# A streaming encoder layer on one core: another order of the steps of its opening

### Which function is being tuned?

```python
def _layer(x, conv_buf, lru_h, ssm_re, ssm_im, p):
    h = _rmsnorm(x, p['norm_mix'])
    z = jnp.einsum('btd,de->bte', h, p['w_in'])                       # 1024 -> 3 * 512
    xl, gl, us = z[..., :LRU_W], z[..., LRU_W:2 * LRU_W], z[..., 2 * LRU_W:]
    xc, new_conv = _causal_conv(xl, conv_buf, p['conv_w'], p['conv_b'])
    hl, new_lru = _rglru(xc, lru_h, ...)                              # gates, then a scan over time
    y_lru = hl * gelu(gl)
    ys, new_re, new_im = _s5(us, ssm_re, ssm_im, ...)                 # 32 groups, 64 complex states, a scan over time
    g = gelu(ys)
    y_ssm = g * sigmoid(einsum('bte,ef->btf', g, p['ssm_w_glu']) + p['ssm_b_glu'])
    mix = concatenate([_rmsnorm(y_lru, ...), _rmsnorm(y_ssm, ...)])
    x = x + einsum('bte,ed->btd', mix, p['w_out'])
    h2 = _rmsnorm(x, p['norm_ffn'])
    return x + einsum('btf,fd->btd', silu(h2 @ w_gate) * (h2 @ w_up), p['w_down']), ...   # 1024 -> 2816 -> 1024
```

### Which lines change?

The list `FIRST` keeps its 231 steps and gets another order; no operation, size or buffer is changed. The order of TensorE's own products stays nearly the same: `ck` 2 goes ahead of the norm of block 1, `ga` 0 ahead of `gl` 2, and `s5` 1 ahead of `xl` 2. On the other engines more moves: the softplus step `pl` goes from behind `xe` 1 to ahead of it, `cv` 1 ahead of `ge` 2, `fv` 1 ahead of `ft` 0, `s5` 1 ahead of `ld` 0, and `xe` 3 and `gg` 3 go later. In the last quarter, the loads `gld` 0 and `gld` 1 go ahead of the stores `gst` 1 and `gst` 3, and `gld` 3 goes behind `s5` 17. Where block 1's products are taken out of their banks (`ue`, `xe`, `ge`, `gg`) moves by a few steps, and its rows of `x` are loaded later.

```diff
-FIRST = [
...
-  ('vs', 3), ('xe', 1), ('pl', 0), ('gg', 1), ('fv', 0), ('ft', 0), ('xl', 1), ('zst', 1, 1), ('zst', 2, 1), ('ft', 1), ('fv', 1), ('zl', 1), ('ft', 2), ('ge', 2), ('gl', 2), ('fy', 0), ('ga', 0), ('gg', 2), ('cv', 1), ('s5', 0), ('bx', 0), ('bx', 1), ('lb', 0), ('ga', 1), ('fv', 2), ('la', 0), ('zst', 3, 1), ('mv', 0), ('lc', 0), ('xe', 2), ('ld', 0), ('xl', 2), ('gg', 3), ('zl', 2), ('s5', 1), ('gl', 3), ('cv', 2), ('ld', 1), ('xl', 3), ('ga', 2), ('xe', 3), ('ge', 3), ('s5', 2), ('s5', 3), ('cv', 3),
...
-  ('s5', 7), ('xe', 0, 1), ('lc', 1), ('lb', 1), ('gl', 1, 1), ('ge', 1, 1), ('s5', 8), ('s5', 9), ('ld', 2), ('gst', 1), ('s5', 10), ('s5', 11), ('ld', 3), ('xl', 1, 1), ('gg', 0, 1), ('s5', 12), ('s5', 13), ('gst', 2), ('xe', 1, 1), ('nls', 0), ('xl', 2, 1), ('wc', 0), ('nls', 1), ('s5', 14), ('s5', 15), ('gg', 1, 1), ('xe', 2, 1), ('gs', 0), ('gld', 0), ('xl', 3, 1), ('wc', 1), ('nl', 0), ('xe', 3, 1), ('s5', 16), ('gst', 3), ('gld', 1), ('gld', 2), ('gld', 3), ('s5', 17), ('ml', 0),
...
+FIRST = [
...
+  ('bt', 2), ('fv', 0), ('bt', 3), ('fv', 1), ('ft', 0), ('vs', 2), ('ge', 1), ('ue', 2, 1), ('ue', 3, 1), ('pl', 0), ('ft', 1), ('zst', 1, 1), ('vs', 3), ('xe', 1), ('xl', 1), ('zst', 2, 1), ('zl', 1), ('cv', 1), ('ft', 2), ('gg', 1), ('tt', 3), ('ga', 0), ('ge', 2), ('gl', 2), ('gg', 2), ('s5', 0), ('bx', 0), ('bx', 1), ('lb', 0), ('ga', 1), ('mv', 0), ('zst', 3, 1), ('fv', 2), ('la', 0), ('lc', 0), ('xe', 2), ('s5', 1), ('ld', 0), ('xl', 2), ('cv', 2), ('fy', 0), ('gl', 3), ('ld', 1), ('xl', 3), ('ga', 2), ('zl', 2), ('ge', 3), ('s5', 2), ('s5', 3), ('xe', 3), ('cv', 3),
...
+  ('xe', 0, 1), ('s5', 7), ('lb', 1), ('gst', 0), ('gl', 1, 1), ('lc', 1), ('ge', 1, 1), ('s5', 8), ('gg', 0, 1), ('gld', 0), ('s5', 9), ('gst', 1), ('ld', 2), ('s5', 10), ('s5', 11), ('xl', 1, 1), ('ld', 3), ('s5', 12), ('s5', 13), ('gs', 0), ('gst', 2), ('xl', 2, 1), ('nls', 0), ('xe', 1, 1), ('wc', 0), ('xe', 2, 1), ('nls', 1), ('s5', 14), ('s5', 15), ('wc', 1), ('xl', 3, 1), ('nl', 0), ('gld', 1), ('xe', 3, 1), ('gg', 1, 1), ('s5', 16), ('gst', 3), ('gld', 2), ('s5', 17), ('gld', 3), ('ml', 0),
...
```

More of the change, by code:

```diff
@@ L97 @@
 X_LOAD = 14
-FIRST = [('x', 0), ('pa', 0), ('sq1', 0), ('h1', 0), ('sq1', 1), ('xr', 0, 1), ('sq1', 2), ('pq', 0), ('pb', 0), ('sq1', 3), ('h1', 1), ('tb', 0), ('h1', 2), ('n1', 0), ('h1', 3), ('sq1', 0, 1), ('h1', 0, 1), ('tb', 1), ('us', 0), ('us', 1), ('ts', 0), ('sq1', 1, 1), ('ue', 0), ('tr', 0), ('tt', 0), ('pc', 0), ('c1', 0), ('h1', 1, 1), ('ue', 1), ('us', 2), ('us', 3), ('ck', 0), ('zst', 0), ('ue', 2), ('cs', 0), ('sq1', 2, 1), ('sq1', 3, 1), ('ue', 3), ('tb', 2), ('c1', 1), ('zst', 1), ('h1', 2, 1), ('cs', 1), ('zst', 2), ('h1', 3, 1), ('zst', 3), ('ts', 1), ('xl', 0), ('ck', 1), ('xe', 0), ('tr', 1), ('ks', 0), ('ks', 1), ('c1', 2), ('ge', 0), ('ts', 2), ('c1', 3), ('gl', 0), ('tb', 3), ('cs', 2), ('n1', 0, 1), ('ck', 2), ('ue', 0, 1), ('tt', 1), ('ck', 3), ('bm', 0), ('cs', 3), ('ks', 2), ('us', 0, 1), ('ue', 1, 1), ('bm', 1), ('zst', 0, 1), ('tr', 2), ('tt', 2), ('gg', 0), ('ks', 3), ('us', 1, 1), ('bt', 0), ('zl', 0), ('us', 2, 1), ('bm', 2), ('bt', 1), ('kt', 0), ('vs', 0), ('bm', 3), ('ts', 3), ('cv', 0), ('gl', 1), ('us', 3, 1), ('bt', 2), ('vs', 1), ('tr', 3), ('bt', 3), ('tt', 3), ('vs', 2), ('ge', 1), ('ue', 2, 1), ('ue', 3, 1), ('vs', 3), ('xe', 1), ('pl', 0), ('gg', 1), ('fv', 0), ('ft', 0), ('xl', 1), ('zst', 1, 1), ('zst', 2, 1), ('ft', 1), ('fv', 1), ('zl', 1), ('ft', 2), ('ge', 2), ('gl', 2), ('fy', 0), ('ga', 0), ('gg', 2), ('cv', 1), ('s5', 0), ('bx', 0), ('bx', 1), ('lb', 0), ('ga', 1), ('fv', 2), ('la', 0), ('zst', 3, 1), ('mv', 0), ('lc', 0), ('xe', 2), ('ld', 0), ('xl', 2), ('gg', 3), ('zl', 2), ('s5', 1), ('gl', 3), ('cv', 2), ('ld', 1), ('xl', 3), ('ga', 2), ('xe', 3), ('ge', 3), ('s5', 2), ('s5', 3), ('cv', 3), ('gl', 0, 1), ('s5', 4), ('zl', 3), ('s5', 5), ('ga', 3), ('xl', 0, 1), ('ge', 0, 1), ('gst', 0), ('bx', 2), ('bx', 3), ('s5', 6), ('la', 1), ('s5', 7), ('xe', 0, 1), ('lc', 1), ('lb', 1), ('gl', 1, 1), ('ge', 1, 1), ('s5', 8), ('s5', 9), ('ld', 2), ('gst', 1), ('s5', 10), ('s5', 11), ('ld', 3), ('xl', 1, 1), ('gg', 0, 1), ('s5', 12), ('s5', 13), ('gst', 2), ('xe', 1, 1), ('nls', 0), ('xl', 2, 1), ('wc', 0), ('nls', 1), ('s5', 14), ('s5', 15), ('gg', 1, 1), ('xe', 2, 1), ('gs', 0), ('gld', 0), ('xl', 3, 1), ('wc', 1), ('nl', 0), ('xe', 3, 1), ('s5', 16), ('gst', 3), ('gld', 1), ('gld', 2), ('gld', 3), ('s5', 17), ('ml', 0), ('wc', 2), ('wc', 3), ('gs', 1), ('gs', 2), ('gl', 2, 1), ('gs', 3), ('wc', 4), ('ml', 1), ('glu', 0), ('glu', 1), ('wc', 5), ('oa', 0), ('ge', 2, 1), ('ns', 0), ('x', 0, 1), ('oa', 1), ('ms', 0), ('ms', 1), ('oa', 2), ('oa', 3), ('gg', 2, 1), ('out', 0), ('out', 1), ('out', 2), ('out', 3), ('out', 4), ('out', 5), ('out', 6), ('h2', 0), ('out', 7), ('gl', 3, 1), ('gg', 3, 1), ('ge', 3, 1), ('h2', 1), ('h2', 2), ('sq2', 0)]
@@ new lines @@
+FIRST = [('x', 0), ('pa', 0), ('sq1', 0), ('h1', 0), ('sq1', 1), ('xr', 0, 1), ('sq1', 2), ('pq', 0), ('pb', 0), ('sq1', 3), ('h1', 1), ('tb', 0), ('h1', 2), ('n1', 0), ('h1', 3), ('sq1', 0, 1), ('h1', 0, 1), ('tb', 1), ('us', 0), ('us', 1), ('ts', 0), ('sq1', 1, 1), ('ue', 0), ('tr', 0), ('tt', 0), ('pc', 0), ('c1', 0), ('h1', 1, 1), ('ue', 1), ('cs', 0), ('us', 2), ('zst', 0), ('c1', 1), ('us', 3), ('ue', 2), ('ck', 0), ('sq1', 2, 1), ('zst', 1), ('ue', 3), ('sq1', 3, 1), ('h1', 2, 1), ('xl', 0), ('zst', 2), ('cs', 1), ('zst', 3), ('tb', 2), ('tr', 1), ('ts', 1), ('ks', 0), ('ck', 1), ('ks', 1), ('c1', 2), ('ge', 0), ('xe', 0), ('c1', 3), ('gl', 0), ('tb', 3), ('ck', 2), ('ts', 2), ('cs', 2), ('n1', 0, 1), ('bm', 0), ('ue', 0, 1), ('ks', 2), ('tt', 1), ('ck', 3), ('h1', 3, 1), ('zst', 0, 1), ('gg', 0), ('ue', 1, 1), ('tr', 2), ('us', 0, 1), ('bm', 1), ('cs', 3), ('zl', 0), ('ks', 3), ('us', 1, 1), ('bt', 0), ('us', 2, 1), ('tt', 2), ('bm', 2), ('vs', 0), ('bt', 1), ('ts', 3), ('kt', 0), ('bm', 3), ('cv', 0), ('gl', 1), ('vs', 1), ('us', 3, 1), ('tr', 3), ('bt', 2), ('fv', 0), ('bt', 3), ('fv', 1), ('ft', 0), ('vs', 2), ('ge', 1), ('ue', 2, 1), ('ue', 3, 1), ('pl', 0), ('ft', 1), ('zst', 1, 1), ('vs', 3), ('xe', 1), ('xl', 1), ('zst', 2, 1), ('zl', 1), ('cv', 1), ('ft', 2), ('gg', 1), ('tt', 3), ('ga', 0), ('ge', 2), ('gl', 2), ('gg', 2), ('s5', 0), ('bx', 0), ('bx', 1), ('lb', 0), ('ga', 1), ('mv', 0), ('zst', 3, 1), ('fv', 2), ('la', 0), ('lc', 0), ('xe', 2), ('s5', 1), ('ld', 0), ('xl', 2), ('cv', 2), ('fy', 0), ('gl', 3), ('ld', 1), ('xl', 3), ('ga', 2), ('zl', 2), ('ge', 3), ('s5', 2), ('s5', 3), ('xe', 3), ('cv', 3), ('gl', 0, 1), ('zl', 3), ('s5', 4), ('s5', 5), ('ga', 3), ('ge', 0, 1), ('bx', 2), ('xl', 0, 1), ('bx', 3), ('gg', 3), ('s5', 6), ('la', 1), ('xe', 0, 1), ('s5', 7), ('lb', 1), ('gst', 0), ('gl', 1, 1), ('lc', 1), ('ge', 1, 1), ('s5', 8), ('gg', 0, 1), ('gld', 0), ('s5', 9), ('gst', 1), ('ld', 2), ('s5', 10), ('s5', 11), ('xl', 1, 1), ('ld', 3), ('s5', 12), ('s5', 13), ('gs', 0), ('gst', 2), ('xl', 2, 1), ('nls', 0), ('xe', 1, 1), ('wc', 0), ('xe', 2, 1), ('nls', 1), ('s5', 14), ('s5', 15), ('wc', 1), ('xl', 3, 1), ('nl', 0), ('gld', 1), ('xe', 3, 1), ('gg', 1, 1), ('s5', 16), ('gst', 3), ('gld', 2), ('s5', 17), ('gld', 3), ('ml', 0), ('wc', 2), ('wc', 3), ('gs', 1), ('gs', 2), ('gl', 2, 1), ('gs', 3), ('wc', 4), ('ml', 1), ('glu', 0), ('glu', 1), ('wc', 5), ('oa', 0), ('ge', 2, 1), ('ns', 0), ('oa', 1), ('gg', 2, 1), ('ms', 0), ('oa', 2), ('oa', 3), ('ms', 1), ('out', 0), ('out', 1), ('out', 2), ('out', 3), ('out', 4), ('out', 5), ('x', 0, 1), ('out', 6), ('out', 7), ('h2', 0), ('gl', 3, 1), ('gg', 3, 1), ('ge', 3, 1), ('h2', 1), ('h2', 2), ('sq2', 0)]
```

### What does the profiler show before the change?

How to read it: one execution, slowest core, us unless ns; L and a number is a source line. 1 busy time by engine, 2 the same in 40 slices (tenths; PEclk the granted TensorE clock), 3 DMA queues, 4 the chain that set the end, 5 groups by cost and what they waited for, 6 DMA issues and landing times.

```text
span 2209.7 us, 29016 instructions
## 1 busy us (share of the span) xinstructions
PE 2155.4 (98%) x11206; PEld 2046.4 (93%) x11206; DVE 1499.8 (68%) x2314; ACT 1052.1 (48%) x1412; POOL 383.1 (17%) x381
## 2 busy tenths in 40 slices
PE   7997999999999999999999999999999999999997
PEld 4555899999999999999999999999999999999996
DVE  8688565878567568985666567566668885664444
ACT  5353532656444465654434555444456464432322
POOL 6234111011221103421100001111003411100001
PEclk9998999999999999999999999999999999999998
DMA  8896433343345345744353333335346633343331
GB/s 254 247 281 189 136 115 115 115 119 118 106 157 179 104 151 183 226 144 124 115 178 121 107 119 117 124 115 177 130 136 169 163 119 106 120 154 119 118 121 61
DMA packets 200552, 317.67 MB, mean 144 GB/s; under 512 B 97184, under 2 KB 131616, under 8 KB 200160
## 3 DMA queue, kind: packets, MB, share of 16 engines
q1 hardware_dynamic: 200288, 315.58, 46.6%
q0 software_dynamic: 128, 0.23, 0.0%
HBM read 287.07 MB, written 29.08 MB: 143 GB/s over the span
## 4 chain that ended last, share of the span: by engine, by line
PE 85%; DVE 7%; ACT 3%; POOL 1%; DMA 1%; issue 1%; SPq 1%; POOLq 0%; DVEq 0%; ACTq 0%
PE acc L1098 26%; PE acc L1100 25%; PE acc L1099 25%; PE acc L1194 5%; DVE w_hl L1313 1%; PE acc L1206 1%; DVE act_hl L1313 1%; POOL tmp L758 1%; DVE x_acc L1313 1%; DVE rstd L1439 1%; PE acc L1228 1%; PE acc L1218 1%; PE acc L1219 1%; DMA zs<-g_dram 1%; ACT act_hl L1067 1%
## 5 line engine op out<-in xcount | busy, mean ns | idle before, releaser
L1098 PE MATMUL acc<-act_hl,w_hl 128*128 128x416 f32 x2448 | 866.5, 354 | 13.0 <-DVE act_hl L1313 6.1
L1099 PE MATMUL acc<-act_hl,w_hl 128*128 128x416 f32 x2448 | 854.0, 349 | 0.0
L1100 PE MATMUL acc<-act_hl,w_hl 128*128 128x416 f32 x2448 | 853.9, 349 | 0.0
L1313 DVE TENSOR_TENSOR w_hl<-w_raw,w_hl 128x1024 fp32r<-128x1024 f32 x416 | 519.1, 1261 | 60.1 <-ACT w_hl L859 59.4
L1098 PEld LDWEIGHTS acc<-act_hl,w_hl 128*128 128x128 f32 x2448 | 460.5, 188 | 23.9 <-DVE act_hl L1313 9.1
L859 ACT ACTIVATE w_hl<-w_raw 128x1024 fp32r<-128x1024 f32 x416 | 431.1, 1051 | 75.2 <-DMA w_raw<-in_w_ffn 62.0
L1099 PEld LDWEIGHTS acc<-act_hl,w_hl 128*128 128x128 f32 x2448 | 461.3, 188 | 2.3 <-issue 1.9
L1100 PEld LDWEIGHTS acc<-act_hl,w_hl 128*128 128x128 f32 x2448 | 460.6, 188 | 1.4
L1313 DVE TENSOR_TENSOR x_acc<-x_acc,acc 128x416 f32<-128x416 f32 x480 | 265.7, 583 | 162.2 <-PE acc L1100 158.2
L758 POOL TENSOR_TENSOR tmp<-tmp 128x416 f32<-128x416 f32 x117 | 150.2, 1283 | 1101.7 <-ACT tmp L870 850.5
L1098 PE MATMUL acc<-ff_hl,w_hl 128*128 128x416 f32 x880 | 312.0, 355 | 4.2 <-issue 3.0
(11 more groups left out here) (200 smaller groups left out, 1854.9 us busy)
## 6 DMA issues: line engine op xcount, KB each, us to landing
w_raw<-in_w_ffn SPq DMA_DIRECT2D x330, 512.0 KB, 3.7
w_raw<-in_w_in SPq DMA_DIRECT2D x60, 512.0 KB, 3.7
w_raw<-in_w_out SPq DMA_DIRECT2D x40, 512.0 KB, 3.3
s5y<-y_dram SPq DMA_DIRECT2D x48, 256.0 KB, 4.5
x_acc<-in_x SPq DMA_DIRECT2D x4, 1664.0 KB, 8.0
out_y<-x_acc SPq DMA_DIRECT2D x8, 832.0 KB, 6.2
s5v<-v_dram SPq DMA_DIRECT2D x48, 128.0 KB, 4.2
w_raw<-in_w_glu SPq DMA_DIRECT2D x10, 512.0 KB, 3.7
```

Source lines behind the costliest of these rows:

```text
L1098: pe.matmul(out, w(0), x(0), start=first, stop=False)
L1099: pe.matmul(out, w(0), x(1), start=False, stop=False)
L1100: return pe.matmul(out, w(1), x(0), start=False, stop=last)
L1313: return v.tensor_tensor(out, x, y, op)
```

### How fast was the old version?

| | before |
|---|---|
| median of 3 runs, us | 2210.96 (2208.62 to 2211.41) |
| the profiled execution's own time, us | 2211.54 |
| its span in the profile, us | 2209.7 |
| TensorE busy, us (share of the span) | 2155.4 (98%) |
| VectorE busy, us | 1499.8 (68%) |
| ScalarE busy, us | 1052.1 (48%) |
| GpSimd busy, us | 383.1 (17%) |
| mean granted clock of TensorE | 0.992 |

### What was expected?

TensorE, 98% busy, sets the time over the whole span, so only the opening can give back, where VectorE binds from 125 to 200 us. 2.4 + 0.9 = 3.3 us, from 2210.96 to 2207.7 us, range 2201 to 2213.

### What happened to the run time?

Change in run time: +0.25%.

| | before | after |
|---|---|---|
| median, us | 2211.11 (2208.62 to 2213.38, 8 runs) | 2216.85 (2215.06 to 2218.6, 8 runs) |
| ratio to before, 95% interval | | 1.0025 (1.0016 to 1.0034) |
| span of the profiled execution, us | 2209.7 | 2216.4 |

What follows compares the result with a forecast made beforehand.

Steps and rivals of the forecast that it cites:

- VectorE binds from 125 to 200 us, with idle time ahead of it: Opening: VectorE is busy 70.5 of 75 us from 125 to 200 us, and idles 10.5 us between 100 and 125 us.
- The softplus, moved into a wait, lets half of its 4.7 us, 2.4 us, reach the S5 steps: Opening: softplus moves into VectorE's 6.35 us wait for block 0's second product; convolution and gates follow at about 105 us.
- 2.4 us, as what reaches the S5 steps: Opening: half of 4.7 us counted, because the first S5 product stays behind another projection on TensorE.
- the 3.3 us of the sum: Whole forecast gain: 2.4 us reaching the S5 steps plus 0.9 us from the last quarter.
- 0.9 us from the last quarter: Opening's end: second quarter's rows load ahead of the last stores; gated product waited 4.90 us for them; 0.9 us counted.
- The strongest other way, 2217.5 us from loads waiting inside the sync queue: Loads waiting for stores hold up two S5 steps, about 9.8 us less 3.3 us won; slower was given 0.15.

### Why was the prediction wrong?

The forecast was 2207.7 us, in 2201 to 2213; the change took 2216.85 us, 0.25% slower than before (1.0016 to 1.0034).

**The main cause.** The change moves steps on every engine, and on one of them, the sync queue that issues loads and stores one behind the other, it puts waits ahead of ready work. TensorE then waits 8.02 us for a load ahead of the third of the 16 steps of the S5 part. Four moved steps that only this queue runs make the outcome:

- A store that needs a result of GpSimd (`ks` 2) was put ahead of 12 table stores (`tt` 1) that were ready at 58 us; the queue stands 12.0 us for it. The next 12 table stores (`tt` 2) were put behind two weight loads and go out at 85.25 us instead of 74.21; with `ks` 2 alone put back these weight loads still hold them until 83.95 us, waiting for TensorE to free a buffer.
- The first loads of the S5 part's second product (`fy` 0), and one for its first product (`fv` 2), were put behind loads of later S5 steps and a copy.

Together the first `s5y` loads go out at 133.76 us instead of 119.80. With all four steps moved back to about their old places, and the rest of the change kept, the kernel took 2207.02 us (0.9975 of before, 0.9965 to 0.9984). With each kernel taken against the kernel before run beside it, the whole change loses 5.7 us and the rest of it alone gains 5.0, so these four steps cost about 10.7. With only the two stores moved back it took 2211.05 us (0.9999, 0.9990 to 1.0008), so the stores account for about 6.0 us and the S5 loads, taken in that order, for the other 4.8. With the one store moved in the old kernel and nothing else it took 2216.03 us (1.0022, 1.0012 to 1.0031). The parts do not add up one by one: with that store alone moved back in the changed kernel the time was only 1.1 us lower, because the weight loads then held the queue, and with the `s5y` loads alone moved back 1.5 us, because the load behind them was then the late one. Neither of these two small gains is clear of noise (ratios 1.0021 and 1.0019, with intervals that overlap that of the change, 1.0025).

A fifth entry stands late as well: the last 12 table stores (`tt` 3) went from 97.46 to 116.82 us, just ahead of the late loads. It kept its new place in the run that took 2207.02 us, so that place alone does not make the loss; whether putting it back alone would mend some of it was not tried.

The start of the third S5 step on TensorE goes with the time, but for one kernel, where the wait moved into the step:

| kernel | third S5 step starts, us | median, us |
|---|---|---|
| before | 135.19 | 2211.11 |
| old, last quarter's new order alone | 135.85 | 2211.08 |
| old, with the one store moved | 139.80 | 2216.03 |
| changed | 139.61 | 2216.85 |
| changed, that store moved back | 138.78 | 2215.75 |
| changed, first `s5y` loads moved back | 131.99, then 6.42 us of waiting inside the step | 2215.4 |
| changed, both stores moved back | 135.37 | 2211.05 |
| changed, both stores and the S5 loads moved back | 131.37 | 2207.02 |

Point by point:

- *VectorE binds from 125 to 200 us, with idle time ahead of it.* This holds for the kernel before, where it was busy 70.5 of these 75 us. In the changed kernel a load binds first: VectorE stands from 132.66 to 142.93 us, for the late step, and is then busy again, 23.83 of 25 us from 150 to 175. What starts late there ends late.
- *The softplus, moved into a wait, lets half of its 4.7 us, 2.4 us, reach the S5 steps.* The size is near, but that the softplus brings it is not shown. VectorE took up the first S5 step at 110.72 us instead of 113.59, 2.9 us earlier. In the kernel before, though, what released that step was a load: the convolution ended at 112.93 us, and VectorE then waited 0.66 us for the step's table (`s5t_wide`). With the one store moved in the old kernel, the softplus in its old place, that load came later and VectorE waited 4.83 us for it. So with the loads as they were, an earlier softplus would have lengthened the wait and started the step no sooner. In the changed kernel the table's load goes out at 104.25 us instead of 108.95, because the last 12 table stores now stand behind it, and VectorE waits for no load there. By these rows, as an estimate, the earlier loads alone could give at most the 0.66 us, the softplus alone nothing, and both the 2.9 us; no run moved either alone. That 2.4 came near is in part luck. VectorE's timeline, before and then after (the softplus ends with the operation at 101.18 us, ahead of taking out the product that it followed before):

```profile
110.91 2.02 DVE L1316 SCALAR_TENSOR_TENSOR tmp<-xl,vec,tmp 128x416 f32<-128x416 f32 x3
113.59 1.15 DVE L1313 TENSOR_TENSOR s5prod<-acc,s5t_wide 128x208 f32<-128x208 f32 x3 [0.66 <-DMA s5t_wide<-t_dram]
```

```profile
101.18 0.16 DVE L1366 TENSOR_SCALAR small<-pz 128x4 f32<-128x4 f32 x1
103.10 0.59 DVE L1313 TENSOR_TENSOR xl<-acc,rstd 128x416 f32<-128x416 f32 x1 [1.76 <-PE acc L1194]
...
110.72 1.15 DVE L1313 TENSOR_TENSOR s5prod<-acc,s5t_wide 128x208 f32<-128x208 f32 x3
...
142.93 1.15 DVE L1313 TENSOR_TENSOR s5prod<-acc,s5t_wide 128x208 f32<-128x208 f32 x3 [10.26 <-issue]
```

- *"2.4 us, as what reaches the S5 steps": this step failed.* It asked when VectorE and TensorE are ready for the S5 steps, and not when their loads arrive. The first two steps came earlier, and the third waited 8.02 us for a load. The sync queue's part of the new order was not read for the waits that cost the time. With the loads in time the gain is there and above the 3.3 us of the sum: the third step starts 3.8 us earlier than before, and the kernel takes 2207.02 us.
- *0.9 us from the last quarter.* Too small to measure here. With the new order of the last quarter alone the kernel took 2211.08 us, 1.0000 of before (0.9991 to 1.0009, some 2 us either way). The second quarter's rows come earlier, as forecast, but the gated product needs all four, and its fourth quarter starts at 218.79 us, against 218.17.
- *The strongest other way, 2217.5 us from loads waiting inside the sync queue.* The queue is the right one and the time is near, which is partly luck: it was looked for in stores of the last quarter that loads wait for, and the new order of that quarter alone costs nothing that can be measured; the entries that cost stand in the queue from 58 to 134 us.

A rule bears on this. The Trainium skill, "DMA: Bandwidth & Descriptors", section "Anatomy of one DMA — SWDGE (gpsimd) path", says that DMA engines do not wait on semaphores and that any such wait happens on the issuing sequencer before dispatch. The trace agrees, for the sync queue: during its 12.0 us for GpSimd, the DMA engines moved 3 GB/s from 65 to 70 us, at a mean share of 0.01.

```profile
65.00:70.00 5.00, 5.00 (x20) 2.83 (x19) 4.96 (x4) 4.04 (x6) 4.83 (x4) 1.00 0.01 3
```

### What carries over to other kernels?

When a list of steps gives the order of every engine, read a reordering once for each engine and above all for the queue that issues the loads: for each entry that moved, ask which engine's result it waits for, when that comes, and what ready work now stands behind it. A wait there is paid much later and under another name, here as a wait of TensorE that the profile marks only "issue", some 60 us later; so follow a late load back through the queue to the first entry that went out late. And a gain on the engine that binds is a gain only if the loads of the step behind it come earlier too.

### What did the runs show of the hardware?

- After the wait of 8.02 us the granted clock of TensorE is 0.80 in the mean from 125 to 150 us, so part of the stretch was at the lower of its two levels, 1.2 GHz: two products of 104 columns behind the wait took 0.63 us, where two took 0.39 before. That may be why a step that starts 4.42 us later costs 5.7 us; no run took the clock's share apart.
- Issuing costs the queue time by itself. The 12 table stores of 106 KB took the sync queue 7.75 to 9.20 us in the traces of these runs where no wait is recorded among them, 0.65 to 0.77 us each. The 9.71 us of one run hold a wait of 1.7 us for ScalarE.
- Moving one load forward in a queue that is late mostly moved the wait: with the three `s5y` loads back in place, TensorE waited 6.42 us for the `s5v` load behind them instead of 8.02 us, and the kernel took 2215.4 us.
